# Other homes and another order for the modulation units of a two-layer S5 and expert backbone

## The edit

- The homes of the units are named in a list, and there are twelve of them: `x0` to `x3` lie where the last blocks of the transposed output table will lie, `a0` and `a1` where the kernels' sums lay, `w0` to `w3` where the start states and the output before GELU lay. The small tables at `pw_off` are packed closer to make room.
- All of the first eight units are loaded without a wait for an earlier one; TensorE transposes the normed input before it multiplies them. Units 8 to 11 are loaded ahead of the transposed input's way through DRAM and are multiplied between the table's transposes, with no other product between them; 12 and 13 after the fourth and the eighth block of end states; 14 to 21 after each block of kernels; 22 to 29 after each `inside`; 30 and 31 behind the start-state products; the rest in the GLU.
- All eight blocks of the output table are transposed before the first end-state product.
- ScalarE evacuates the table's blocks 0 and 1 between parts of the modulation; VectorE makes the reciprocal of the norm and `B_dif` before the powers. `mod_evac(1)` and `mod_evac(2)` stand earlier.
- The GLU weights come in one transfer, the first feed-forward loads ahead of units 38 to 47, and ScalarE's rounding of those weights behind the squares.

```diff
--- before.py
+++ after.py
...
@@ -161,13 +159,23 @@
 
             return at((5760, k_off + 2048, k_off + 2048, 21056, 21056, 21056)[n], 512, of=s5_mem)
 
-        ring_a = [at(x, 2048, of=s5_mem) for x in (e_off + 4096, e_off + 6144, ring_off, ring_off + 2048)]
-
-        def ada_slot(u):
-
-            if u < KT:
-                return u % NADA, u // NADA + 1
-            return 2 + u % 2, (u - KT) // 2 + 3
+        ADA_AT = dict(e0=e_off + 4096, e1=e_off + 6144, r0=ring_off, r1=ring_off + 2048, x0=16384, x1=18432, x2=20480, x3=22528,
+                      a0=ring_off - 4096, a1=ring_off - 2048, w0=25664, w1=27712, w2=29760, w3=31808)
+        ADA_IN = ("e0 e1 r0 r1 x0 x1 x2 x3  e0 e1 r0 r1  r0 r1 r0 r1 r0 r1 r0 r1 r0 r1  a0 a1 r0 r1 a0 a1 r0 r1"
+                  "  w0 w3 w1 w2 a0 a1 r0 r1  w0 w3 w1 w2 w0 w3 w1 w2 w0 w3").split()
+
+        def ada_ring(u):
+
+            return at(ADA_AT[ADA_IN[u]], 2048, of=s5_mem)
+
+        def ada_loads(u):
+
+            return ADA_IN[:u + 1].count(ADA_IN[u])
+
+        def ada_before(u):
+
+            same = [v for v in range(u) if ADA_IN[v] == ADA_IN[u]]
+            return same[-1] + 1 if same else 0
 
...
@@ -275,15 +283,23 @@
 
                 for u in range(first, last):
                     l, r, k = u // (3 * KT), u // KT % 3, u % KT
-                    slot, loads = ada_slot(u)
-                    if u >= NADA:
-                        sp.wait_ge(S("ada_used"), u - (NADA if u < KT else NRING) + 1)
-                    sp.dma_start(ring_a[slot], ada_w[l, k * P:(k + 1) * P, r * 2048:(r + 1) * 2048]).then_inc(ada_full[slot], 16)
+                    slot = ADA_IN[u]
+                    if ada_before(u):
+                        sp.wait_ge(S("ada_used"), ada_before(u))
+                    elif slot in ("a0", "a1"):
+                        sp.wait_ge(S("tk_done"), 8)
+                        sp.wait_ge(S("t_out"), 128)
+                    elif slot in ("w0", "w3"):
+                        sp.wait_ge(S("y_done"), 2)
+                    elif slot in ("w1", "w2"):
+                        sp.wait_ge(S("z_out"), 128)
+                    sp.dma_start(ada_ring(u), ada_w[l, k * P:(k + 1) * P, r * 2048:(r + 1) * 2048]).then_inc(ada_full[slot], 16)
 
             ada_load(0, KT)
             sp.wait_ge(S("xn_pe"), KT)
             for j, src in enumerate((c_re, c_im)):
                 sp.dma_start(C_sb[:, j], src).then_inc(S("c_in"), 16)
+            ada_load(KT, KT + 4)
             for k in range(KT):
                 sp.wait_ge(S("u_mod"), 2 * (k + 1))
                 sp.dma_start(u_d[k * 8:(k + 1) * 8].rearrange("g h b a -> (g h) (b a)"), xnT[:, k]).then_inc(S(f"u_out{k // 4}"), 16)
@@ -292,23 +308,13 @@
                 for c in range(CH):
                     sp.dma_start(U_sb[c * GW:(c + 1) * GW, h * HG:(h + 1) * HG],
                                  u_d[h * HG:(h + 1) * HG, :, CH - 1 - c, :].rearrange("g h a -> h g a")).then_inc(S(f"U_in{h}"), 16)
-            ada_load(KT, 31)
+            ada_load(KT + 4, 30)
 
             glu_v = glu_w.rearrange("(k p) n -> p k n", p=P)
             sp.wait_ge(S("m_done"), 8)
-            sp.dma_start(glu_sb[:, 0:KT - 1], glu_v[:, 0:KT - 1]).then_inc(S("glu_in"), 16)
             sp.wait_ge(S("mod_out"), 128)
-            sp.dma_start(glu_sb[:, KT - 1:KT], glu_v[:, KT - 1:KT]).then_inc(S("glu_in"), 16)
+            sp.dma_start(glu_sb[:, :], glu_v).then_inc(S("glu_in"), 16)
             sp.dma_start(hlat, x_in.rearrange("(t p) n -> p t n", p=P)).then_inc(S("x_again"), 16)
-            ada_load(31, ADA_UNITS)
-            sp.wait_ge(S("y_done"), 2)
-            sp.dma_start(at(P, 3, P), consts[:, 1:4]).then_inc(S("consts_in"), 16)
-            sp.wait_ge(S("z_out"), 128)
-
-            sp.wait_ge(S("z_in"), 32)
-            sp.wait_ge(S("rows_a"), 96)
-            sp.dma_start(poolw, pool_w.rearrange("g (k p) n -> p g k n", p=P)).then_inc(S("pool_in"), 16)
-            sp.dma_start(rt_sb, router.rearrange("(k p) n -> p k n", p=P)).then_inc(S("pool_in"), 16)
 
             ffn_w = {"gate": w_gate, "up": w_up, "down": w_down}
 
@@ -317,10 +323,21 @@
                 u = ffn_unit(kind, c)
                 if u >= NSLOT:
                     sp.wait_ge(S("low"), u - NSLOT + 1)
+                elif u == 2:
+                    sp.wait_ge(S("ada_used"), ADA_UNITS)
                 sp.dma_start(ring[:, u % NSLOT], ffn_w[kind][c]).then_inc(full[u % NSLOT], 16)
 
+            ada_load(30, 38)
+            sp.dma_start(at(P, 3, P), consts[:, 1:4]).then_inc(S("consts_in"), 16)
             ffn_load("gate", 0)
             ffn_load("up", 0)
+            ada_load(38, ADA_UNITS)
+            sp.wait_ge(S("z_out"), 128)
+
+            sp.wait_ge(S("z_in"), 32)
+            sp.dma_start(poolw, pool_w.rearrange("g (k p) n -> p g k n", p=P)).then_inc(S("pool_in"), 16)
+            sp.dma_start(rt_sb, router.rearrange("(k p) n -> p k n", p=P)).then_inc(S("pool_in"), 16)
+
             for c in range(1, NF0):
                 if c == 3:
                     sp.wait_ge(S("h1"), 2)
...
@@ -399,11 +416,11 @@
             for b in range(4):
                 kernels_sum(b)
             kernels_to_dram(0)
+            mod_out(1)
+            bias_in(2)
             for b in range(4, 8):
                 kernels_sum(b)
             kernels_to_dram(1)
-            mod_out(1)
-            bias_in(2)
             mod_out(2)
             for n in range(3, 6):
                 bias_in(n)
...
@@ -543,7 +563,6 @@
                 if b == 0:
                     for h in range(2):
                         act.wait_ge(S(f"u_out{h}"), 64)
-                    act.wait_ge(S("ada_used"), KT)
                 for j in range(2):
                     n = 2 * b + j
                     act.wait_ge(S("e_bank"), n + 1)
@@ -604,37 +623,38 @@
                     act.dma_start(z_d.rearrange("(b a) c -> a b c", b=CH)[:, :, c0:c0 + BG * GW],
                                   y_sb[32 * q:32 * q + 32, h]).then_inc(S("z_out"), 16)
 
-            xn_evac()
+            act.wait_ge(S("b_dif"), 1)
+            nc.scalar.activation(B_nim[:, 0:GROUPS], B_nim[:, 0:GROUPS], ACT.Copy, scale=-1.0).then_inc(S("b_nim"), 1)
             act.wait_ge(S("pow_ready"), 1)
             powers_out(pwE, Npow[:, 1:CH + 1, 0], "W_out")
-            act.wait_ge(S("b_dif"), 1)
-            nc.scalar.activation(B_nim[:, 0:GROUPS], B_nim[:, 0:GROUPS], ACT.Copy, scale=-1.0).then_inc(S("b_nim"), 1)
+            xn_evac()
             mod_evac(0)
-            modulate()
-            for b in range(6):
+            mod_channels()
+            modulate(0, 2)
+            E_evac(0)
+            modulate(2, 4)
+            E_evac(1)
+            modulate(4, KT)
+            for b in range(2, 8):
                 E_evac(b)
-            e_evac(0)
-            E_evac(6)
-            e_evac(1)
-            E_evac(7)
             act.wait_ge(S("V_ready"), 1)
             powers_out(pwG, V_tab[:, :, 0], "V_out")
-            for b in range(2, 8):
+            for b in range(8):
                 e_evac(b)
             for b in range(4):
                 kernels_evac(b)
+            mod_evac(1)
             kernels_evac(4)
             kernels_evac(5)
             toeplitz_in(0)
             kernels_evac(6)
             kernels_evac(7)
-            mod_evac(1)
             start_states(1, 0, 1)
             toeplitz_in(1)
+            mod_evac(2)
             toeplitz_in(2)
             start_states(2, 1, 16)
             toeplitz_in(3)
-            mod_evac(2)
             start_states(3, 16, 28)
             start_states(4, 28, NCH)
             y_gelu(0)
@@ -673,12 +693,12 @@
                 v = u_tok.rearrange("p t (c n) -> p (t c) n", c=2)[:, j]
                 nc.scalar.activation(v, v, ACT.Sigmoid).then_inc(S("sigm"), 1)
             act.wait_ge(S("glu_pe"), 4)
-            ffn_high("gate", 0)
-            ffn_high("up", 0)
-
             squares(hlat, u_tok, small[:, 8:10], "sq1", "h1")
             act.wait_ge(S("ms1"), 1)
             nc.scalar.activation(small[:, 8:10], small[:, 8:10], ACT.Sqrt).then_inc(S("rt1"), 1)
+            act.wait_ge(S("ada_used"), 38)
+            ffn_high("gate", 0)
+            ffn_high("up", 0)
             mod_evac(5)
 
             def xT_evac(base, bks):
...
@@ -831,9 +850,9 @@
                         pe.wait_ge(S("mod_c"), KT + 1)
                     if n >= 2 and k == 0:
                         pe.wait_ge(S("mod_row"), n - 1)
-                    pe.wait_ge(ada_full[slot], 16 * loads)
+                    pe.wait_ge(ada_full[ADA_IN[u]], 16 * ada_loads(u))
                     for q in range(4):
-                        ins = mm(bank[n % 2][32 * q:32 * q + 2, :], cs[:, 1, k], ring_a[slot][:, q * 512:(q + 1) * 512],
+                        ins = mm(bank[n % 2][32 * q:32 * q + 2, :], cs[:, 1, k], ada_ring(u)[:, q * 512:(q + 1) * 512],
                                  start=k == 0, stop=False, tile_position=(0, 32 * q), skip_group_check=True)
```

(70 more changed lines are left out.)

## The computation

```python
for i in range(DEPTH):                       # DEPTH = 2, D_MODEL = 1024, SEQ = CTX_LEN = 256
    # c and c_ctx: m = silu(c) @ ada_w[i] + ada_b[i], split in six: ada_w[i] is (1024, 6144) f32
    sh_m, sc_m, g_m, sh_f, sc_f, g_f = ada_params(c, ada_w[i], ada_b[i])
    u_lat = modulate(rms_norm(h_lat, norm_mix[i]), sh_m, sc_m)
    ...
    # i = 0: s5_mixer = 64 groups of 16 channels, 64 complex states, both directions,
    #        latent scans start from the context's end state; y = C h + d u, then
    #        z = gelu(y); out = z * sigmoid(z @ glu_w + glu_b)
    # i = 1: pool_mixer (windows 2, 4, 8, 16 in a grid row)
    h_lat = h_lat + g_m * y_lat
    # i = 0: ffn = (silu(h @ w_gate) * (h @ w_up)) @ w_down, inner width 2816
    # i = 1: top-2 of 8 experts of inner width 3584
    h_lat = h_lat + g_f * ffn(modulate(rms_norm(h_lat, norm_ffn[i]), sh_f, sc_f))
return rms_norm(h_lat, norm_final)           # all float32
```

## Where the time went without the edit

| | before |
|---|---|
| time, median of 3 | 1668.78 us |
| profiled execution: time, span | 1655.65 us, 1654.0 us |
| TensorE busy | 1419.4 us, 86% |
| VectorE busy | 1149.6 us, 70% |
| ScalarE busy | 910.5 us, 55% |
| chain that ended last, by engine | PE 80%, DMA 8%, DVE 6%, ACT 2% |
| share of "DMA s_mem<-ada_w" in that chain | 5% |

### Its profile

How to read it: one execution, slowest core, us unless ns; L and a number is a source line. 1 busy time by engine, 2 the same in 40 slices (tenths; PEclk the granted TensorE clock), 3 DMA queues, 4 the chain that set the end, 5 groups by cost and what they waited for, 6 DMA issues and landing times.

```text
span 1654.0 us, 19636 instructions
## 1 busy us (share of the span) xinstructions
PE 1419.4 (86%) x8150; PEld 1145.7 (69%) x8150; DVE 1149.6 (70%) x935; ACT 910.5 (55%) x770; POOL 57.5 (3%) x98
## 2 busy tenths in 40 slices
PE   4598555857999853999999999999999999999991
PEld 2486223317999742788888888888888888888881
DVE  6897800025545335588888888889888888889883
ACT  5573130123343231577776767777777767678661
POOL 0003101000000001000000000000000000000001
PEclk9566768877999975899999999999999999999996
DMA  7903998579754414599999999999999999999972
GB/s 310 153 1 133 285 284 308 216 272 382 280 190 173 154 56 174 194 383 368 393 378 376 393 371 373 399 377 361 410 368 369 400 374 374 397 376 373 382 276 90
DMA packets 96673, 493.13 MB, mean 298 GB/s; under 512 B 20112, under 2 KB 31632, under 8 KB 43072
## 3 DMA queue, kind: packets, MB, share of 16 engines
q1 hardware_dynamic: 75488, 453.44, 72.9%
q10 hardware_dynamic: 13904, 16.26, 3.8%
q0 software_dynamic: 7184, 22.08, 3.5%
HBM read 471.85 MB, written 19.90 MB: 297 GB/s over the span
## 4 chain that ended last, share of the span: by engine, by line
PE 80%; DMA 8%; DVE 6%; ACT 2%; issue 1%; POOL 1%; SPq 1%; ACTq 0%; DVEq 0%; POOLq 0%
PE bank L1098 12%; PE bank L1102 12%; PE bank L1099 12%; PE bank L1125 6%; PE bank L1126 6%; PE bank L1130 6%; DMA s_mem<-ada_w 5%; PE bank L890 3%; PE bank L1006 3%; PE bank L1007 3%; PE bank L1011 3%; PE bank L987 2%; PE bank L836 2%; PE bank L1110 1%; PE bank L1033 1%; PE bank L1034 1%
## 5 line engine op out<-in xcount | busy, mean ns | idle before, releaser
L1383 DVE TENSOR_TENSOR w_lo<-weight_ring,w_hi 128x2048 fp32r<-128x2048 f32 x369 | 824.2, 2286 | 76.7 <-ACT w_hi L648 76.1
L648 ACT ACTIVATE w_hi<-weight_ring 128x2048 fp32r<-128x2048 f32 x369 | 685.7, 1915 | 70.6 <-PE bank L1130 55.5
L1098 PE MATMUL bank<-w_hi,x_hi 128*128 128x512 f32 x896 | 355.9, 397 | 1.4 <-DVE x_lo L1503 1.4
L1099 PE MATMUL bank<-w_hi,x_lo 128*128 128x512 f32 x896 | 350.3, 391 | 0.0
L1102 PE MATMUL bank<-w_lo,x_hi 128*128 128x512 f32 x896 | 240.7, 391 | 1.2 <-DVE w_lo L1383 1.2
L1102 PEld LDWEIGHTS bank<-w_lo,x_hi 128*128 128x128 f32 x896 | 168.8, 188 | 36.9 <-DVE w_lo L1383 1.7
L1098 PEld LDWEIGHTS bank<-w_hi,x_hi 128*128 128x128 f32 x896 | 169.2, 189 | 35.8 <-DVE x_lo L1503 1.8
L1099 PEld LDWEIGHTS bank<-w_hi,x_lo 128*128 128x128 f32 x896 | 169.3, 189 | 33.5
L1125 PE MATMUL bank<-w_hi,h_hi 128*128 128x512 f32 x448 | 175.2, 391 | 1.4 <-DVE h_lo L1498 1.4
L1126 PE MATMUL bank<-w_hi,h_lo 128*128 128x512 f32 x448 | 174.4, 389 | 0.0
L762 ACT ACTIVATE late_mem<-bank 128x512 f32<-128x512 f32 x56 | 33.5, 598 | 189.9 <-PE bank L1102 189.9
(11 more groups left out here) (241 smaller groups left out, 1278.5 us busy)
## 6 DMA issues: line engine op xcount, KB each, us to landing
weight_ring<-e_gate SPq DMA_DIRECT2D x112, 1024.0 KB, 7.4
weight_ring<-e_up SPq DMA_DIRECT2D x112, 1024.0 KB, 8.1
weight_ring<-e_down SPq DMA_DIRECT2D x112, 1024.0 KB, 7.1
s_mem<-ada_w SPq DMA_DIRECT2D x48, 1024.0 KB, 7.5
weight_ring<-w_gate SPq DMA_DIRECT2D x11, 1024.0 KB, 5.9
weight_ring<-w_up SPq DMA_DIRECT2D x11, 1024.0 KB, 6.7
weight_ring<-w_down SPq DMA_DIRECT2D x11, 1024.0 KB, 4.8
expert_rows<-late_mem POOLq DMA_DIRECT2D x1, 8192.0 KB, 52.7
```

What stands on the lines that cost most here:

```text
L648: nc.scalar.activation(w_hi[:, u % NPIECE], ring[:, u % NSLOT], ACT.Copy).then_inc(S("high"), 1)
L1098: mm(dst, x_hi[:, 4 * half + k, 0:P], wh[:, k], start=half == 0 and k == 0, stop=False)
L1099: mm(dst, x_lo[:, 4 * half + k, 0:P], wh[:, k], start=False, stop=False)
L1383: tt(w_lo[:, u % NPIECE], ring[:, u % NSLOT], w_hi[:, u % NPIECE].bitcast(F32), SUB).then_inc(S("low"), 1)
```

## Forecast, written ahead of the run

Prediction: the first 380 us are bound by arrival of 48 modulation units of 1 MB, not TensorE's work; 28.9 + 9.5 + 8 = 46.4 us off gives 1622 us, 8 times in 10 between 1606 and 1641 us.

## Timing with the edit

The kernel now needs 3.0% less time.

| | before | after |
|---|---|---|
| time, median | 1668.72 us (4 runs, 1663.01 to 1669.55) | 1617.04 us (4 runs, 1616.29 to 1617.88) |
| ratio, 95% interval | | 0.9698 [0.9675, 0.972] |
| profiled execution: time, span | 1655.65, 1654.0 us | 1616.94, 1615.3 us |
| TensorE, VectorE, ScalarE busy | 1419.4, 1149.6, 910.5 us | 1409.3, 1149.5, 909.6 us |
| mean granted TensorE clock | 0.905 | 0.916 |

The change takes 51.7 us off the median and 38.7 us off the profiled spans. The profiled execution of before was shorter than all its other executions: across this study they took 1662.67 to 1672.48 us, and where the granted clock was recorded it was 0.894 to 0.903. The traces can account for 38.7 us only. The engines did the same work. TensorE was busy for 10.1 us less, at a higher granted clock; the rest came out of waits.

What follows compares the result with a forecast made beforehand.

Steps and rivals of the forecast that it cites:

- Middle stretch, 28.9 us expected off: Before the start-state products: waits for modulation units of 10.47, 10.16 and 8.30 us on the chain taken as gone, 28.9 us.
- The start costs and gives about the same.: At the start: ScalarE reaches first table copies some 5 us earlier, all end-state products come behind the last transpose; about even.
- the recurrence on VectorE as the floor below the units: Below the middle stretch's three waits for units lies VectorE's recurrence, expected to be ready by then; no size of its own.
- GLU, 9.5 us expected off: In the GLU stretch: four more homes let units run ahead, removing waits of 4.71 and 4.76 us, 9.5 us.
- Behind the GLU, 8 us expected off: Behind the GLU: earlier first feed-forward loads and rounding behind the squares remove 8 us of an 8.39 us wait.
- The experts are only moved: Behind the changed stretches: the experts are bound by TensorE and only shift in time; no gain counted.

## Afterwards

### Why the prediction came close in its sum and missed in its terms

The main cause of the gain: before, the modulation units of the GLU stretch came through two buffers, so that TensorE waited for one after each of the first three GLU products, and the first feed-forward weights were loaded only behind the last unit. With eight and then four buffers there, and those weights ahead of the last ten units, both waits went. This late part put alone into the kernel before brought 40.5 us of 47.7 us (1624.18 against 1664.72 us). Undoing the buffers alone in the changed kernel (and with them the place of one unit, which goes ahead of the start-state products again) cost 27.9 us (1644.96 us), undoing only the place of the first weights and of their rounding 12.8 us (1629.82 us).

- **Middle stretch, 28.9 us expected off.** The prediction took three waits for units, 10.47, 10.16 and 8.30 us, as gone by the start-state products. This step failed: those began only 6.2 us earlier (241.6 instead of 247.8 us). From the last end-state product to there the kernel gained 17.0 us (91.7 instead of 108.7 us), but up to that last end-state product it had lost 10.8 us. With the late part undone the kernel took 1656.5 us, 8.2 us under the kernel before in the medians, while its trace shows start-state products 2.2 us earlier and no shorter span; so where these 8.2 us lie is not shown. The term was oversized, for the two reasons that follow.
- **"The start costs and gives about the same."** This was wrong by 10.8 us in the traces: the last end-state product starts at 149.9 instead of 139.1 us. Before, two of the eight blocks of end-state products ran between the last transposes, in gaps in which TensorE otherwise waited for VectorE and ScalarE. The change ends the transposes 8.0 us earlier (the products behind them start at 90.5 instead of 98.5 us), but puts all eight blocks there: two more of 6.9 us each at a granted clock of 0.50 (1.2 GHz), a unit of 1.8 us among them and a wait of 2.8 us for ScalarE. With the two blocks put back in their old place the last end-state product starts at 140.8 us and the kernel took 1607.34 us, 9.7 us less than the changed one; what is left of the 10.8 us, 1.7 us, is about the unit.
- **Removing one wait uncovers the next.** The three waits did not vanish but moved: in the changed kernel the chain has 6.33, 4.83 and 9.73 us between the kernels' products, and 4.99 us for a unit whose buffer waits for the kernels' write to DRAM. Two more of before, 5.24 and 6.01 us, which the prediction did not count, are gone. Under them lie the Toeplitz matrices read back, which were on the chain before too: 3.8 us in which ScalarE issued eight loads from 197.83 us on, and 13.70 us of transfer. In the changed kernel the same eight go out from 209.12 us on, their issue takes 11.3 us and the transfer 10.05 us, and TensorE waits 16.4 instead of 4.5 us for them. They go out after the second block of Toeplitz products, which stands behind the unit that waits for the kernels' write, and after ScalarE has emptied the modulation's bank, which the change moved ahead of them; the latter costs 2 us at most, by an estimate from the block's end at about 207 us. I took the first waits for the cause of the rest, as they delay that write. The chip refused this: with the kernels' products done without the units between them, the kernel took 1623.58 us, 6.5 us more, and the queues moved 182 instead of 222 GB/s from 150 to 200 us. What sets this stretch, the bytes, the buffers, the way of the kernels through DRAM or the order and the issue time of ScalarE's loads, stays open. The prediction had the recurrence on VectorE as the floor below the units; no row shows TensorE waiting for it there, and the Toeplitz loads end last.
- **GLU, 9.5 us expected off.** The mechanism was right and the size too small: the GLU took 36.8 instead of 54.6 us from first to last product, 17.8 us less, and it began 2.6 us sooner after the start-state products. The prediction read two waits, 4.71 and 4.76 us, and left out a third of 4.82 us between them; together they are 14.3 us. It also left out one of 9.92 us ahead of the first GLU product; that wait is gone too, but only 2.6 us came of it, as the way of the GLU's own input through DRAM (6.27 and 10.28 us of transfers on the chain) now stands there. The rest of the 17.8 us is the clock, which it did not count: the last three of the four GLU products took 7.67, 8.76 and 9.14 us before and take 7.07, 7.06 and 7.08 us now. The granted clock in the stretches around them was 0.88, 0.83 and 0.79 before, each after TensorE had stood still for a unit, and is 1.00 (2.4 GHz) now. The Trainium skill says the same in "TensorE: Matmul & The Clock Gate", section "HAM oscillation — how this bites in real kernels": a loop that waits for a transfer before each group of products starts each group at the halved clock. The traces agree with it here: with the buffers undone, so that TensorE waits about 4.9 us ahead of these products again, they take 8.76 to 9.08 us again.
- **Behind the GLU, 8 us expected off.** The mechanism was right and the size somewhat small: 10.7 us between the traces, 12.8 us when undone alone. The 8.39 us of the transfer were the visible part; SyncE's issues of the router's and feed-forward's loads ahead of it and the rounding ahead of the squares stood in the same row. Their shares were not measured one by one.
- **The experts are only moved.** Right: from the first feed-forward product to the end it takes 1267.7 us before and 1265.4 us after.

Against the 46.4 us of the forecast the traces show 6.2 us to the first start-state product, 0.9 us lost in those, 2.6 us to the GLU, 17.8 us in it, 10.7 us behind it and 2.3 us in all the rest: 6.2 - 0.9 + 2.6 + 17.8 + 10.7 + 2.3 = 38.7 us. An oversized first term was made up by undersized ones, and, against the median's 51.7 us, by about 13 us that the compared traces don't show. Those 13 us are the distance of the profiled execution of before (1655.65 us) from its median (1668.72 us); they stay unlocated. That the sum came near is luck in both.

### What to carry to other kernels

When weights stream through a ring beside other work, price a home by the stretch in which TensorE otherwise waits for it; homes that are free only late can bring more than those free early. Look at what one moved block does to an engine that had gaps before and has none after: work that filled a gap for nothing costs its full length behind it. And before taking waits off, sum all of them in the stretch, with the slower products behind each, and ask what lies directly under them (here the kernels' way through DRAM and the issue of its loads).

### What the runs showed of the hardware that was not expected

- TensorE can be busy without a gap and still be granted half its clock: from 100 to 138 us, in the end-state products (128x128 weights, 64 columns, float32), the clock was 0.50 throughout with 37.74 us of 38 busy in the changed kernel and 38.00 in the one before, and a block of 32 took 6.9 us. In the kernel before the same products ran at 1.00 from 90 to 95 us, between two transposes, and a block took 3.68 us. The feed-forward's products ran at 1.00 when equally busy, from 400 to 450 us. Why the end states are not granted more from 100 us on was not tested.

```profile
400.00:450.00 50.00, 50.00 (x355) 47.12 (x354) 24.11 (x15) 19.16 (x15) 0.00 (x0) 1.00 0.54 203
```

- A load took longer where more was moved beside it: with the units left over, 392 instead of 345 GB/s were moved from 200 to 225 us, and the 16 Toeplitz loads into `common_mem` (128 KB each, issued by ScalarE) took 9.2 us from issue to landing (median) instead of 6.8 us, while SyncE issued units. The Trainium skill states in "DMA: Bandwidth & Descriptors", section "Issuing engines are not separate DMA queues", that transfers started by different engines run on the same 16 DMA engines and interleave. The numbers fit it, though no run here takes the units away to show it alone.
- The same kernel before took 1655.65 us at a mean granted clock of 0.905 and 1672.48 us at 0.894, on the same inputs. The changed kernel stayed within 1616.29 to 1617.88 us at 0.913 to 0.916.
